# The residual added by an accumulating DMA instead of by GpSimd, in a two-layer gated trunk

**Profile.** How to read it: one execution, slowest core, us unless ns; L and a number is a source line. 1 busy time by engine, 2 the same in 40 slices (tenths; PEclk the granted TensorE clock), 3 DMA queues, 4 the chain that set the end, 5 groups by cost and what they waited for, 6 DMA issues and landing times.

```text
span 955.8 us, 16069 instructions; the slowest of 8 cores (953.7 to 955.8 us)
## 1 busy us (share of the span) xinstructions
PE 929.7 (97%) x4641; PEld 434.0 (45%) x4641; DVE 591.6 (62%) x1007; ACT 424.3 (44%) x1103; POOL 427.0 (45%) x365
## 2 busy tenths in 40 slices
PE   6979999999999999999999999999999999999997
PEld 2434444444444444444444444444444444444443
DVE  3385686977878687787845555463545636456435
ACT  4253446345344634534355362634635354362312
POOL 3330544365254435426537363463535535355342
PEclk9998999999999999999999999999999999999999
DMA  7999233466414342433978534153431525222134
GB/s 163 173 207 226 101 122 87 155 110 203 107 67 140 104 154 67 159 106 88 209 189 173 155 133 115 50 150 104 141 87 67 165 78 155 67 85 93 46 110 154
DMA packets 61734, 121.05 MB, mean 127 GB/s; under 512 B 6592, under 2 KB 35520, under 8 KB 61520
## 3 DMA queue, kind: packets, MB, share of 16 engines
q1 hardware_dynamic: 52736, 103.11, 35.1%
q0 software_dynamic: 8912, 16.91, 12.0%
HBM read 103.35 MB, written 33.55 MB: 143 GB/s over the span
## 4 chain that ended last, share of the span: by engine, by line
PE 80%; ACT 5%; issue 4%; DVE 4%; POOL 3%; DMA 2%; DVEq 0%; ACTq 0%; SPq 0%; POOLq 0%
PE psG L428 52%; PE psO L549 18%; PE psG L509 7%; ACT xs L585 2%; DMA Win<-win 2%; PE psG L522 1%; PE psG L549 1%; ACT xs L572 1%; POOL ring L951 1%; POOL small L933 1%; DVE small L791 1%; ACT tmpo L659 1%; DVE tmpo L886 1%; ACT vbuf L632 1%; DMA cst_sb<-cst 1%
## 5 line engine op out<-in xcount | busy, mean ns | idle before, releaser
L428 PE MATMUL psG<-hT,Win 128*128 128x512 bf16 x2560 | 571.5, 380 | 2.8 <-DVE tmps L805 1.8
L428 PEld LDWEIGHTS psG<-hT,Win 128*128 128x128 bf16 x2560 | 247.4, 98 | 293.1 <-issue 10.9
L951 POOL TENSOR_TENSOR ring<-ring,tmpo 128x1024 f32<-128x1024 f32 x60 | 147.9, 2466 | 85.8 <-DVE tmpo L886 85.8
L659 ACT ACTIVATE tmpo<-psO 128x1024 f32<-128x1024 f32 x60 | 61.3, 1021 | 146.4 <-PE psO L549 146.3
L549 PE MATMUL psO<-Wout,yT 128*128 128x512 bf16 x512 | 115.7, 379 | 0.0
L509 PE MATMUL psG<-Wv,hT 128*128 128x512 bf16 x512 | 113.1, 379 | 0.2 <-DVE tmpa L814 0.2
L549 PE MATMUL psO<-Win,yT 128*128 128x512 bf16 x464 | 104.8, 379 | 0.0
L940 POOL TENSOR_TENSOR yT<-tmpa,tmps 128x512 bf16<-128x512 f32 x64 | 80.9, 1270 | 42.4 <-DVE tmps L805 42.0
L945 POOL TENSOR_TENSOR small<-small,cstA 128x1 f32<-128x1 f32 x64 | 42.2, 660 | 127.8 <-DVE small L862 124.6
L632 ACT ACTIVATE vbuf<-psG,small 128x512 bf16<-128x512 f32 x64 | 46.3, 773 | 119.3 <-DVE small L799 119.3
L585 ACT ACTIVATE xs<-ring,small 128x256 bf16<-128x256 f32 x224 | 92.8, 498 | 11.2 <-POOL small L914 11.2
(11 more groups left out here) (88 smaller groups left out, 784.1 us busy)
## 6 DMA issues: line engine op xcount, KB each, us to landing
ring<-x SPq DMA_DIRECT2D x72, 512.0 KB, 5.8
ring<-x SPq DMA_DIRECT2D x224, 128.0 KB, 4.1
x<-ring SPq DMA_DIRECT2D x32, 512.0 KB, 3.3
out<-ring SPq DMA_DIRECT2D x31, 512.0 KB, 2.9
Win<-win POOLq DMA_DIRECT2D x8, 512.0 KB, 12.9
Win<-winz POOLq DMA_DIRECT2D x8, 512.0 KB, 14.2
Wout<-wout POOLq DMA_DIRECT2D x4, 512.0 KB, 17.8
Wv<-winv POOLq DMA_DIRECT2D x4, 512.0 KB, 15.7
```

The lines of the kernel that those rows point to most:

```text
L428: i = e.matmul(out=dst, lhsT=Win[:, slot, dk, :], rhs=rhs[:, dk, :], start=(dk == 0), stop=(dk == 7))
L659: e.activation(out=tmpo[nOut[s] % 2][:, :], in_=pso(k, j), func=AF.Square, accum_out=c_pss(k, j)).then_inc(a_po, 1)
L951: e.tensor_tensor(out=x_in[:, :], in0=x_in[:, :], in1=tmpo[n % 2][:, :], op=ALU.add).then_inc(g_add, 1)
```

**Timings so far.**

| | before |
|---|---|
| time, median of 3 runs | 958.05 us (957.82 to 958.16) |
| the profiled execution's own time | 957.4 us |
| its span on the slowest core | 955.8 us |
| TensorE busy | 929.7 us (97%) |
| VectorE busy | 591.6 us (62%) |
| GpSimd busy | 427.0 us (45%) |
| of that the 60 additions of the residual | 147.9 us, 2466 ns each |
| ScalarE busy | 424.3 us (44%) |
| SyncE waiting for the additions | 532.1 us in 51 waits |
| mean granted clock of TensorE, per core | 0.991 to 0.993 |

**Reference program.**

```
for i in range(2):
    h = rmsnorm(x, pre_norm[i])
    m = even_layer(h, ...) if i == 0 else odd_layer(h, ...)
    x = x + rmsnorm(m, post_norm[i])
# even: proj = h @ w_in; gated conv and pooled branches, each times silu; concat @ w_out
# odd:  u, v, z = split(h @ w_in); y = u * (tril(w_s) v + b) * silu(z); m = y @ w_out
```

**Change tried.** For all rows but those of the last tile (60 of 64), GpSimd no longer adds. It issues a DMA from `tmpo` to the row of the ring, both on chip, with an accumulate operation of addition. Each ring buffer gets a semaphore of its own that the DMA raises by 16, and all who waited for the addition wait for that one: the store of the row, ScalarE's square into the same `tmpo` two out-projections later, and VectorE's `pg` in the last tile.

```diff
-                    e.tensor_tensor(out=x_in[:, :], in0=x_in[:, :], in1=tmpo[n % 2][:, :], op=ALU.add).then_inc(g_add, 1)
+                    e.dma_start(out=x_in[:, :], in_=tmpo[n % 2][:, :], accum_op=ALU.add).then_inc(added(k, j)[0], 16)
...
+        s_add = [sem(f"added{i}") for i in range(RING)]
...
+        outs = [s for s in ORDER if s[0] == "out"]
+        sums, in_buffer = {}, [0] * RING
+        for s in outs:
+            if s[1] < NB - 1:
+                r = use["ldr", s[1], s[2]] % RING
+                in_buffer[r] += 1
+                sums[s[1:]] = (s_add[r], 16 * in_buffer[r])
+        added = lambda k, u: sums[k, u]
...
 # SyncE, ahead of the store
-                        e.wait_ge(g_add, nOut["out", k, u])
+                        e.wait_ge(*added(k, u))
...
 # ScalarE, ahead of the square
-                        e.wait_ge(g_add, nOut[s] - 2)
+                        e.wait_ge(*added(*outs[nOut[s] - 3][1:]))
...
 # VectorE, pg of the last tile
-                        e.wait_ge(g_add, n - 2)
+                        e.wait_ge(*added(*outs[n - 3][1:]))
```

More of the change, by code:

```diff
@@ L242, in build_nc @@
                                  "dve_lnv", "dve_nm", "dve_sv", "dve_uz", "dve_pv", "dve_to", "dve_pg", "dve_tr", "dve_gm")]
-        g_r, g_c0, g_ya, g_lr, g_yh, g_pr, g_add = [
-            sem(n) for n in ("pool_r", "pool_c0", "pool_ya", "pool_lr", "pool_yh", "pool_pr", "pool_add")]
+        g_r, g_c0, g_ya, g_lr, g_yh, g_pr = [
+            sem(n) for n in ("pool_r", "pool_c0", "pool_ya", "pool_lr", "pool_yh", "pool_pr")]
+        s_add = [sem(f"added{i}") for i in range(RING)]
         block = es.enter_context(nc.Block())
```

**Effect.** About level: a run takes 0.44% more time than it did.

The kernel takes 963.29 us (median of 7 executions, 959.86 to 1108.84) against 957.53 us before (7 executions, 956.89 to 958.16). Without the one of 1108.84 us the median of after is 961.8 us; the ratio, taken without it, is 1.0044, with a 95% interval of 1.0027 to 1.0062. The time is that of the slowest core, and the cores now differ: spans of 951.6 to 961.8 us in the profiled execution, where before they lay between 953.7 and 955.8. Six of the eight cores are at or under 955.7 us. One execution of after, and nearly all on the chip of the first four experiments, had cores at a lower granted clock (0.81 to 0.96), so those experiments are read by stretches and by undisturbed cores, those whose mean granted clock was 0.985 or more.

What follows compares the result with a forecast made beforehand. TensorE was taken to bound the kernel except at the end, with 0 to 1 us to gain; 7 - 2.35 - 0.3 put the end 4.4 us later. Forecast 962.5 us, range 959.6 to 968.

Steps and rivals of the forecast that it cites:

- the end: After the last of the 60 additions: the longer addition delays two loads and the third row's update, 4.4 us later.
- some us to the upper side: Eighth tile: additions behind weight loads on GpSimd's queue can land later still, adding some us to the upper side.
- 7 for the transfer: Accumulating transfer in place of the 2.35 us addition: estimated 7 us, bounds 5 to 10.
- 0.3 of slack: At the end, third row's update comes right ahead of VectorE's work on the last product; slack about 0.3 us.
- the 0 to 1 us that was allowed: Gain from taking 60 additions of 2.35 us off GpSimd, next to nothing as TensorE bounds the kernel: 0 to 1 us.
- No out-projection waits for the addition itself: Middle: VectorE, unchanged, releases psO, so the additions leaving GpSimd give back 0 to 1 us.
- one full stretch of the even tiles: Stretch in the middle where TensorE is busy for all of 110 us, given as evidence that TensorE bounds the kernel.
- The strongest way to the other side: Transfer lands about like a store (2.9 us), end moves 0.3 us, GpSimd's shorter queue returns 0.5 us: 957.8 us.

Runs made afterwards that it cites:

- the first four experiments: Changed kernel with GpSimd adding again: last; tiles 6, 7; all but 6, 7; 6, 7 and last. First three 986.89, 985.71, 993.66 us against 985.86 before; fourth's undisturbed execution 955.35.

**Why the time was predicted rightly and the reasons only in part.**

The time, 963.29 us where 962.5 was said, lies in the range, but the sum that led to it was made of other parts. It was 4.4 us for the end and nothing more. Measured were 2.2 us for the end, 2.6 us gained in the odd tiles, and stalls that the sum did not have. That these three add up to about the predicted time is luck. The stalls decide the outcome.

**Main cause: stalls while the odd layer's weights are loaded.** Tiles 6 and 7 are the last two of the even layer. Their eight accumulating transfers share the 16 transfer engines with twelve weight loads and the row traffic. In that stretch the store of a row took 10.3 us (median) in place of 3.5, and loads of rows wait for stores. On some cores one row of the residual then came too late: GpSimd waited 10.0 us for it, and TensorE stood for 6.1 us and then ran 3.4 us at a granted clock of 0.50, which cost about 2.0 us more (an estimate from the lengths of its products, up to 634 ns in place of 379).

The experiments show that these eight additions do it. With only them by DMA, and the other 52 on GpSimd, five of 20 cores at full clock (a mean granted clock of 0.985 or more) took 957.9 to 964.0 us, where before the change none of 38 on the same chip took more than 957.7. With these eight back on GpSimd and the other 52 by DMA none of 24 cores at full clock took over 956.2 us; with all 60 by DMA eleven of 52 took 957.4 to 962.4. In the profiled execution the stall cost the slowest core 6.9 us against the same core before, about as much as its span grew by (6.6 us); what the odd tiles gave and what the end took cancel on it (-2.7 and +2.7 us). The prediction named such delays as "some us to the upper side" and left them out of the sum: that is the step that failed. Most cores do not stall, but the time is that of the slowest of eight, and in each of the six executions with all cores at full clock the slowest took 958.3 to 962.4 us.

**The end: right mechanism, sized too large.** The prediction had the last addition delay the store, the two loads behind it and the update of the third row, by 4.4 us: 7 for the transfer, less 2.35 for the addition and 0.3 of slack. It happened in that order, but the end grew from 6.4 to 8.7 us (medians over cores), by 2.2, and with the last addition alone back on GpSimd it was 6.3 us again. The term that was too large is the transfer: the last one landed 4.6 us after its issue on seven cores and 5.9 on the slowest (median of that core's 60: 5.6). Two smaller things were not in the sum. GpSimd issued it 0.7 us later behind VectorE's work than it had begun to add: it had stood idle 1.53 us, and now 2.23. And the load behind it became quicker, with medians over the cores of 6.3 and 5.3 us from issue to landing. The 0.3 us of slack is not in the rows: the update of the third row ended at 950.26 us (948.97 + 1.29) and VectorE's work on the last product began at 950.24.

The Trainium skill, in "DMA: Bandwidth & Descriptors", section "Anatomy of one DMA — SWDGE (gpsimd) path", gives about 2.0 us plus the bytes over 436 GB/s for a transfer that GpSimd issues; for 512 KB that would be 3.2 us, an estimate. The trace does not agree: on the slowest core these transfers took 5.6 us as a median, and 4.6 us at the least.

**The middle gained more than the 0 to 1 us that was allowed.** "No out-projection waits for the addition itself" was true and not enough. GpSimd works in order, and in the odd tiles the product that it makes after the addition came late to ScalarE, VectorE and at last TensorE, for a few tenths of a microsecond in each tile. From the 36th to the 60th out-projection all cores gained 2.6 us (355.3 to 352.7). It is GpSimd's time that does this. With the odd tiles' additions by DMA, and GpSimd held 1.96 us longer each time by work on nearly no data, it was held 2.87 us instead of the addition's 2.36; the stretch then took 358.8 us, more than before the change. VectorE's own time hardly moved there (173.0 us busy before, 172.6 after, between 590 and 930 us), so it was not a slower VectorE that the change relieved. The prediction read one full stretch of the even tiles and took it for the whole middle; the odd tiles show waits of 0.3 us, once a tile, and shorter ones of 0.1 us next to them.

**The strongest way to the other side**, the transfer as quick as a store and the kernel at 957.8 us, did not come about: the last transfer took 4.6 us or more and not 2.9. A faster kernel was nevertheless there, by another way, though by only 0.3%: with the transfers kept to the odd tiles and the last addition left on GpSimd it takes 954.67 us against 957.94 (ratio 0.9968, 0.9957 to 0.998).

What stays open is how much of the slow stretch is due to the order on GpSimd's queue, where an addition stands behind weight loads issued before it, and how much to the sharing of the engines; the two were not tried apart. The trace of the slowest core has signs of both. SyncE's stores slowed as well, which are not on that queue, and in the odd tiles additions took 9.3 to 10.3 us among loads of rows with no weight load in flight: that is sharing. And the addition issued at 472.2 us landed at 485.4, after the three weight loads issued 12 to 14 us ahead of it, of which the last landed at 482.4: that fits the order on the queue, but does not show it.

**What to carry to other kernels.**

An engine that hands work to the transfer queues trades its own time for latency and traffic, so it should do so where the engine's order is in the way (the odd tiles here, 2.6 us) and not beside bulk loads or right before the end. For the slowest of several cores, ask of the most crowded stretch what happens on the unluckiest core, not on the median one. And a gain in busy time (40 us of VectorE here) is worth nothing in a stretch where nobody waits for that engine.

**What the runs showed of the hardware.**

- An accumulating transfer of 512 KB within the chip's own memory took more engine time per byte than loads and stores. The 60 of them moved 31.5 MB and added 16.9% of the 16 engines' span (28.9 - 12.0); 103.11 MB of loads and stores took 35.5%. That is 0.54% against 0.34% per MB. It takes the share of the weight loads, which are also on GpSimd's queue, as unchanged. Whether the adding, the two ends on chip or the queue makes the difference was not tried apart.
- VectorE's additions of two operands in on-chip memory could be held up by GpSimd's addition. Before, they took up to 2.4 and 2.7 us in their two groups; after, 0.9 at most (core 1, 95 to 500 us; the larger group before and after, min/median/max in ns):

```profile
L761 DVE TENSOR_TENSOR tmpw<-tmpw x39: 692/698/2674, 109.0 to 461.2; 128x512 f32<-128x512 f32 x20, 128x516 f32<-128x516 f32 x7, 128x524 f32<-128x524 f32 x6, 128x520 f32<-128x520 f32 x6
```

```profile
L772 DVE TENSOR_TENSOR tmpw<-tmpw x39: 691/694/705, 108.6 to 459.1; 128x512 f32<-128x512 f32 x20, 128x516 f32<-128x516 f32 x7, 128x524 f32<-128x524 f32 x6, 128x520 f32<-128x520 f32 x6
```

The Trainium skill says in "SBUF — State Buffer", section "Who interferes with whom", that a VectorE instruction with two inputs in SBUF (the on-chip memory) contends with a GpSimd instruction that reads SBUF, and calls it an exclusive lock. The trace agrees: the longest, 2674 ns, is 1.98 us over the median of 698 ns, and one addition of GpSimd took 2.36 us.
